# A decoder layer's first block in the FFN's idle PSUM banks, with its weight casts held to the gate and up products

**Profiler page.** How to read it: one execution, slowest core, us unless ns; L and a number is a source line. 1 busy time by engine, 2 the same in 40 slices (tenths; PEclk the granted TensorE clock), 3 DMA queues, 4 the chain that set the end, 5 groups by cost and what they waited for, 6 DMA issues and landing times.

```text
span 1685.6 us, 27035 instructions; the slowest of 8 cores (1679.5 to 1685.6 us)
## 1 busy us (share of the span) xinstructions
PE 1525.1 (90%) x9154; PEld 785.8 (47%) x9154; DVE 976.1 (58%) x1733; ACT 551.6 (33%) x1046; POOL 238.5 (14%) x244
## 2 busy tenths in 40 slices
PE   1775657999999999999999999999999999999996
PEld 1352325444654456444654446444554446444442
DVE  5256413666666675666656575666656575662735
ACT  2442322333433343333333343333433343331110
POOL 4012200011101120011101120111101120110101
PEclk9887778999999999999999999999999999999998
DMA  9999996223633245223632246323542344323542
GB/s 193 251 165 149 132 131 202 100 101 125 213 138 105 103 156 213 101 101 125 212 138 101 100 152 216 109 100 123 208 146 101 100 150 163 113 94 132 185 165 100
DMA packets 62349, 240.77 MB, mean 143 GB/s; under 512 B 7484, under 2 KB 7772, under 8 KB 61556
## 3 DMA queue, kind: packets, MB, share of 16 engines
q1 hardware_dynamic: 54104, 196.01, 34.9%
q0 software_dynamic: 7248, 39.88, 13.3%
q10 hardware_dynamic: 864, 3.15, 0.6%
HBM read 240.62 MB, written 38.80 MB: 166 GB/s over the span
## 4 chain that ended last, share of the span: by engine, by line
PE 73%; DVE 14%; issue 5%; DMA 3%; ACT 2%; POOL 1%; DVEq 1%; ACTq 0%; SPq 0%; POOLq 0%
PE PB L531 51%; PE PB L763 15%; DMA WS<-wi_s 3%; DVE TOK L949 2%; DVE OGB L1100 2%; DVE SGF L1132 1%; DVE LNS L935 1%; PE PB L555 1%; DVE LNS L936 1%; POOL LNS L483 1%; DVE AT L1140 1%; DVE TOK L1154 1%; DVE PT L1109 1%; PE PB L721 1%; ACT HB L798 1%
## 5 line engine op out<-in xcount | busy, mean ns | idle before, releaser
L531 PE MATMUL PB<-HT,WS 128*128 128x512 bf16 x3392 | 786.6, 384 | 23.6 <-DMA WS<-wi_s 12.8
L531 PEld LDWEIGHTS PB<-HT,WS 128*128 128x128 bf16 x3392 | 320.9, 99 | 401.9 <-issue 62.0
L763 PE MATMUL PB<-WS,AT 128*128 128x512 bf16 x1328 | 298.9, 379 | 1.0 <-DVE TOK L1154 0.5
L483 POOL TENSOR_TENSOR LNS<-LNS,C 128x1 f32<-128x1 f32 (+1 forms) x97 | 140.2, 1445 | 948.6 <-DVE LNS L940 948.5
L925 ACT ACTIVATE SGF<-PB 128x512 f32<-128x512 f32 x176 | 104.9, 596 | 388.2 <-PE PB L531 387.9
L1132 DVE SCALAR_TENSOR_TENSOR SGF<-SGF,PB 128x512 f32<-128x512 f32 x176 | 120.6, 685 | 169.8 <-ACT SGF L925 169.5
L763 PEld LDWEIGHTS PB<-WS,AT 128*128 128x128 bf16 x1328 | 126.4, 98 | 152.3 <-issue 11.9
L1140 DVE SCALAR_TENSOR_TENSOR AT<-SGF,PB 128x512 bf16<-128x512 f32 x176 | 120.4, 684 | 56.0 <-PE PB L531 54.0
L949 DVE SCALAR_TENSOR_TENSOR TOK<-TOK,LNS,LNC 128x1024 f32<-128x1024 f32 x96 | 123.0, 1282 | 33.3 <-POOL LNS L483 33.1
L531 PE MATMUL PB<-WS,HT 128*128 128x256 bf16 (+1 forms) x1152 | 120.5, 266 | 15.0 <-DMA WS<-wi_s 15.0
L531 PE MATMUL PB<-W_OUT,OT 128*128 128x512 bf16 x512 | 120.5, 390 | 12.2 <-DVE OGB L1100 9.0
(11 more groups left out here) (139 smaller groups left out, 1348.2 us busy)
## 6 DMA issues: line engine op xcount, KB each, us to landing
WS<-gu_s SPq DMA_DIRECT2D x176, 512.0 KB, 3.6
WS<-wd_s SPq DMA_DIRECT2D x88, 512.0 KB, 3.2
WS<-wi_s SPq DMA_DIRECT2D x63, 512.0 KB, 4.3
TOK<-x SPq DMA_DIRECT2D x32, 512.0 KB, 8.8
out<-TOK POOLq DMA_DIRECT2D x32, 512.0 KB, 3.4
gu_s<-w_gu POOLq DMA_DIRECT2D x22, 512.0 KB, 13.8
wd_s<-w_fd POOLq DMA_DIRECT2D x11, 512.0 KB, 29.4
WS<-w_in POOLq DMA_DIRECT2D x5, 512.0 KB, 14.6
```

Source lines behind the costliest of these rows:

```text
L483: pool.tensor_tensor(out=L[:, 14:15], in0=L[:, 14:15], in1=C32[0:L.shape[0], C_NH:C_NH + 1], op=ALU.pow).then_inc(g_rs, 1)
L531: ins = pe.matmul(o, lhsT=l, rhs=r, start=(idx == 0), stop=(idx == n - 1))
L763: ins = pe.matmul(PB[own + j][:, :], lhsT=AT[:, fc, j * 128:(j + 1) * 128], rhs=W[:, w0:w0 + 512], start=(fc == 0), stop=(fc == NFC - 1))
```

**Starting point.**

- profiled execution: 1687.16 us
- its span on the slowest core: 1685.6 us (cores 1679.5 to 1685.6)
- lowest timed run: 1690.91 us
- TensorE matmuls busy: 1525.1 us, 90%
- VectorE, ScalarE, GpSimd busy: 976.1, 551.6, 238.5 us
- mean DMA rate: 143 GB/s
- granted TensorE clock, slowest core: 0.968

**Reference program.**

```python
h = layer_norm(concat([meta, x], axis=1), ln_in_g, ln_in_b)
proj = h @ w_in + b_in            # q, k, v of attention; q, k, v, r and gate rank of GLA
o_s = sliding_window_gqa(q_s, k_s, v_s, sinks)   # window 128, 8 heads, 2 KV heads, ALiBi
o_g = rms_norm(chunked_gla(q_g, k_g, v_g, log_g), gla_norm_g) * silu(r_g)
h = layer_norm(ALPHA * h + concat([o_s, o_g]) @ w_out, ln1_g, ln1_b)
ffn = (silu(h @ w_gate) * (h @ w_up)) @ w_down   # D_FF = 2816
h = layer_norm(ALPHA * h + ffn, ln2_g, ln2_b)
return h[:, N_META:]
```

**Change tried.** Block 0's scores, PV and out-projection get fixed banks among 4 to 7 and no longer take part in the turn of banks 0 to 3. During the first FFN period GpSimd waits at each `gp` until TensorE has finished that gate and up pair, before it goes on to the casts listed after it. A score step asks for its two or three banks before its first matmul, not each before its own. In `end_steps`, which serves blocks 1 to 7, the transpose `ot` of the last tile moves behind the first down-projection step.

```diff
@@ end_steps
-    s = [("c1", b, 0), ("c1", b, 1), ("ot", b, 3)] + d[0] + d[1] + [("op", b, 3), ("n1", b, 3)] + d[2]
+    s = [("c1", b, 0), ("c1", b, 1)] + d[0] + [("ot", b, 3)] + d[1] + [("op", b, 3), ("n1", b, 3)] + d[2]
@@ bank_plan
         k = NBANK.get(kind, 0)
+        if b == 0 and kind in ("sc", "pv", "op"):
+            banks[step] = {"sc": [4, 5, 6], "pv": [7], "op": [4 + 2 * (i % 2), 5 + 2 * (i % 2)]}[kind]
+            continue
@@ GpSimd
                 elif kind == "pv" and b == 0:
                     on.wait_ge(p_pv, i + 1)
+                elif kind == "gp" and b == 0:
+                    on.wait_ge(p_gu, 2 * i + 2)
@@ TensorE, kind == "sc"
-                    o = bank(bk[0], a_pt, n0 + 1)
-                    pe.matmul(o[:, :], lhsT=KST[:, k, 128 + 128 * j:256 + 128 * j], rhs=qv, start=True,
-                              stop=True).then_inc(p_sc, 1)
+                    own = bank(bk[0], a_pt, n0 + 1)
+                    prev = bank(bk[1], a_pt, n0 + 2) if t > 0 else None
+                    met = bank(bk[2], a_ptm, n + 1)
+                    pe.matmul(own[:, :], lhsT=KST[:, k, 128 + 128 * j:256 + 128 * j], rhs=qv, start=True, stop=True).then_inc(p_sc, 1)
                     if t > 0:
-                        o = bank(bk[1], a_pt, n0 + 2)
-                        pe.matmul(o[:, :], lhsT=KST[:, k, 128 * j:128 + 128 * j], rhs=qv, start=True,
-                                  stop=True).then_inc(p_sc, 1)
-                    o = bank(bk[2], a_ptm, n + 1)
-                    pe.matmul(o[0:16, :], lhsT=KMT[:, k, t, :], rhs=qv, start=True, stop=True).then_inc(p_sc, 1)
+                        pe.matmul(prev[:, :], lhsT=KST[:, k, 128 * j:128 + 128 * j], rhs=qv, start=True, stop=True).then_inc(p_sc, 1)
+                    pe.matmul(met[0:16, :], lhsT=KMT[:, k, t, :], rhs=qv, start=True, stop=True).then_inc(p_sc, 1)
```

**Effect.** The edit hardly moved the run time (-0.49%).

| | before | after |
|---|---|---|
| median | 1690.91 us | 1681.21 us |
| ratio after to before | | 0.9951 (95% interval 0.9940 to 0.9962) |
| profiled execution, span | 1687.16, 1685.6 us | 1682.0, 1680.4 us |
| spans of the eight cores | 1679.5 to 1685.6 us | 1675.5 to 1680.4 us |

The kernel is faster by 0.49%: 0.0049 x 1690.91 = 8.3 us, between 6.4 and 10.1. The forecast was 20 us. In some timed runs of this study the cores of one die had a lower granted clock; the comparisons leave those out, and the one figure that they still blur, that of the last experiment, is read beside its profiled execution.

What follows compares the result with a forecast made beforehand. The prediction took TensorE, working almost without gaps, to fill nearly the whole span, with stops mainly in the first 300 us. From 1,688 us it took 18 + 4 - 2 = 20 us: 1,668 us, range 1,648 to 1,690.

Steps and rivals of the forecast that it cites:

- part of the time saved in block 0's attention is kept: First 300 us: the 12 us saved mostly reach the same full DMA queues earlier and are only partly kept.
- asking for all score banks at once costs 2 us: Score steps: asking for all three banks at once gives back 0.2 us where one is late, perhaps 2 us.
- its way to the other side: Input weights: earlier casts fill the queue, weights land no sooner, late score banks cost 5 us: 1,693 us.
- own banks save some 12 us there: Block 0, 70 to 160 us: waits for shared PSUM banks sum to roughly 20 us; own banks remove 12 us.
- the 18 that it expected of the first 300 us: First 300 us: own banks, only partly kept, and the held casts together save 18 us.
- The hold was counted at 14 us: First FFN: the last three down-projection casts, about 5 us apart, move some 14 us of traffic into the empty stretch.
- 4 us gained by the moved transpose: Later blocks: the transpose's 1.78 us wait shrinks to about 0.6 us behind one down-projection step, seven times: 4 us.

Runs made afterwards that it cites:

- the last experiment: The change with all eleven down-projection casts held behind the fifth to fifteenth gate and up pair, instead of three; ratio 0.9940, profiled execution 1668.11 us.

**Why the forecast was right in direction and wrong in size.**

The main cause of the outcome: the gain comes from holding back weight casts, three of the down-projection above all, and block 0's faster attention brings nothing, because its 23 us turn into a wait for the first gate and up weights. With the hold alone, on the old banks, the kernel took 0.9925 of the time before; with everything but the hold, 1.0028; with the whole change, 0.9951. The hold is thus worth 0.75% by itself and 0.77% within the change.

Two steps of the forecast failed: that part of the time saved in block 0's attention is kept, and that asking for all score banks at once costs 2 us. The forecast had both in its way to the other side: earlier casts fill the queue so that weights land no sooner, and late score banks cost 5 us, 1,693 us in all. What that left out is the gain of the hold.

- The forecast said that the stops in block 0's attention are waits for shared PSUM banks, and that own banks save some 12 us there. The mechanism was right and the size too small: an out-projection that had waited 5.78 us for a bank now waits for nothing, and that stretch ends at 150.0 us instead of 173.1.
- It then counted these 12 us as partly kept, 4 of the 18 that it expected of the first 300 us. This is the first step that failed: nothing is kept. The first gate product starts at 178.5 us, against 175.3 before, after a wait of 27.5 us for its weights. The faster block releases casts more quickly than the DMA engines carry them: 17 from 72.5 to 147.6 us, one in 4.4 us, where two take 10 us. Without a pause between casts, SyncE's queue gets one packet for each cast packet, 64 and 64 in 10 us, and moves 0.23 MB; without casts it moves 2.7 MB. All that is queued there, stores of input weights first, lands when the casts have run dry.
- That was tested. With six casts taken out of the first block and put later, the wait was gone and the first gate product started at 153.0 us. With two other loads moved out of the way instead, the wait stayed at 26.1 us. With one cast more before the first gate product, in the kernel without the hold, the wait was 30.8 us on the slowest core. So the casts under way decide, by their number or their want of a pause, and not the place of those two loads in the queue.
- The Trainium skill, page "DMA: Bandwidth & Descriptors", section "Queues, rings and completion order", states that each DMA engine takes turns between queues and changes over only at packet boundaries. The trace agrees as far as it goes: as it counts packets, the two busy queues moved 64 and 64. What each gets in bytes then follows from its packets, 16 KB and 3.6 KB on average here.
- The hold was counted at 14 us, for three casts of about 5 us moved into an empty stretch. The size was right: the hold alone measured 0.75%, 12.7 us (10.0 to 15.6). Holding all eleven down-projection casts removed both waits for input weights and started the value projection at 228.0 us instead of 252.2.
- In the later blocks the forecast was 4 us gained by the moved transpose and 2 us lost by asking for all score banks at once. The first was near, the second is the other step that failed. With the banks asked for one by one and the rest of the change kept, a block took 189.35 us, against 190.18 before and 190.24 with the change: the transpose gives 0.83 us a block and the banks cost 0.89 us. Counted from block 1's first attention transpose to the end, medians of the eight cores, the kernel before took 1382.1 us, the hold alone 1383.3 (its casts are not quite free there), the change 1385.4, and the change with the banks asked for one by one 1377.9. So the transpose gives 5.4 us in all and asking at once costs 7.5 us. The forecast priced only the 0.2 us of one delayed matmul; a tile of 128 tokens grew from 23.99 to 24.31 us, and on six cores a drop of the granted clock after a wait of 2.04 us added 1.6 us to the period from block 1 to block 2. Without this part the kernel took 0.9901 of the time before, 16.7 us less, which is not far from the forecast.
- The likely sum is then 12.7 from the hold, 5.4 from the transpose, less 7.5, or 10.6 us, and 8.3 (6.4 to 10.1) were measured. The 2.3 us between them are no more than the interval of the hold alone allows, and the two were measured on different chips. In the traces the first gate product, 3.2 us later, delays nothing behind it: block 1's first attention transpose begins at 294.0 us with the change and at 293.7 us with the hold alone (medians). Whether the bank move itself costs or gives anything in time was not separated, since no run changed the banks alone.

**What to carry to other kernels.**

Where a stage ends against a full queue, making it faster moves its requests into that queue sooner; ask what will still be ahead of the next weights when it ends. Transfers that nobody waits for yet should be held behind work that needs the engines, but casts put off can starve the loads beside which they then run: new waits of 15.76 and 5.48 us appeared here in that way. A semaphore wait put ahead of a group of matmuls instead of inside it is not free: over many tiles it cost more here, 7.5 us, than a well-placed transpose gave, 5.4 us.

**What the hardware showed that was not expected.**

- While both had work, the casts' queue and SyncE's moved an equal number of packets, 64 and 64 in 10 us, and not of bytes. Beside casts, whose packets hold 16 KB on average, SyncE's transfers fell to 0.23 MB in 10 us, a tenth of the 2.4 to 2.8 MB that they reached in windows without new casts.
- A store of 512 KB, issued near 62 us, landed after 45 us in the kernel before and after 108 us with the change, with the same order in SyncE's queue; the pauses between the casts differ.
- The issue itself was held up: SyncE spent 27.1 us on issuing two loads of 512 KB after the change, against 7.6 us before.
